# GpSimd takes over one multiply of the attention softmax, and TensorE waits for it at the fourth transpose

### What does this kernel compute?

```python
def _sink_softmax(s, sink):
    sink_b = jnp.broadcast_to(sink.astype(jnp.float32), s.shape[:-1] + (1,))
    pr = jax.nn.softmax(jnp.concatenate([s, sink_b], axis=-1), axis=-1)
    return pr[..., :-1]

def _swa_sample(q, kk, vv, sink):
    ...
    sc = jnp.einsum('btkgd,bskd->bkgts', q, kk,
                    preferred_element_type=jnp.float32) * (HEAD_DIM ** -0.5)
    pr = _sink_softmax(sc, sink.reshape(N_KV_HEADS, GROUP)[None, :, :, None, None])
    o = jnp.einsum('bkgts,bskd->btkgd', pr.astype(vv.dtype), vv)
```

### What does the change do?

The multiply of the sample block's probabilities leaves VectorE and becomes a GpSimd instruction. VectorE's reciprocal now raises a semaphore that GpSimd waits for and that VectorE itself waits for in place of the one before; GpSimd raises another, and TensorE waits for it ahead of the fourth transpose of the first half of each block.

```diff
+        inverse_ready, sample_ready = sem("inverse_ready"), sem("sample_ready")
...
@@ GpSimd, ahead of its wait for the gates
+            for j in range(KC):
+                pool.wait_ge(inverse_ready, j + 1)
+                o = 25 * (j % 2) + 15
+                pool.tensor_scalar(psm[:, j % 2, 0:192], psm[:, j % 2, 0:192], st[:, o + 4:o + 5], None, ALU.mult).then_inc(sample_ready, 1)
             pool.wait_ge(gate_ready, 1)
...
@@ TensorE, transposed(j)
                     for blk in range(4):
+                        if n == 0 and blk == 3:
+                            pe.wait_ge(sample_ready, j + 1)
                         src = psm[:, j % 2, P * n:P * n + P] if blk == 3 else pp[:, 2 * (j % 2) + n, P * blk:P * blk + P]
...
@@ VectorE, probabilities(j)
                 link(nc.vector.tensor_tensor(acc, acc, es, ALU.add))
-                link(nc.vector.reciprocal(acc, acc))
-                nc.vector.tensor_scalar(psm[:, j % 2, 0:192], psm[:, j % 2, 0:192], acc[:, 4:5], None, ALU.mult)
+                nc.vector.reciprocal(acc, acc).then_inc(inverse_ready, 1)
+                v.wait_ge(inverse_ready, j + 1)
                 for h in range(2):
```

### What did one profiled run look like?

The page is one execution under the profiler, slowest core; times in us unless marked ns, Lnnn a source line. Parts: engine busy times, 40 slices in busy tenths (PEclk is TensorE's granted clock), DMA queues, the critical chain, the costliest instruction groups (busy, mean ns, idle before and its releaser), DMA issues.

```text
span 1498.6 us, 23059 instructions
## 1 busy us (share of the span) xinstructions
PE 1455.8 (97%) x7942; PEld 1275.7 (85%) x7942; DVE 1209.5 (81%) x1448; ACT 1007.1 (67%) x1271; POOL 34.9 (2%) x62
## 2 busy tenths in 40 slices
PE   6999999999998999999999999999999999999996
PEld 6999999999977888888888888888888888888776
DVE  6745555458776799999999999999989999999886
ACT  5533333356684777877877877777787777787673
POOL 2000000000000000000000000000000000000000
PEclk9999999999999999999999999999999999999998
DMA  9434444435502899999999999999999999999941
GB/s 351 170 142 159 146 144 148 161 127 183 190 30 92 319 373 391 366 388 388 356 400 377 344 418 381 370 388 377 372 391 373 381 375 388 393 364 399 368 158 36
DMA packets 66051, 437.59 MB, mean 292 GB/s; under 512 B 8483, under 2 KB 11171, under 8 KB 14928
## 3 DMA queue, kind: packets, MB, share of 16 engines
q1 hardware_dynamic: 62816, 426.77, 73.9%
q0 software_dynamic: 2768, 9.89, 2.6%
q10 hardware_dynamic: 416, 0.26, 0.1%
HBM read 428.11 MB, written 8.77 MB: 292 GB/s over the span
## 4 chain that ended last, share of the span: by engine, by line
PE 91%; DVE 6%; ACT 1%; issue 1%; DMA 1%; SPq 0%; POOL 0%; DVEq 0%; ACTq 0%
PE PS L693 88%; PE PS L1050 2%; DVE s_Sl L1125 1%; DMA s_raw<-in_w_trunk 1%; DVE s_Al L1138 1%; PE PS L1015 0%; DVE s_rstd L1134 0%; ACT s_Sh L420 0%; DVE s_hT L1159 0%; DVE s_xT L1210 0%; DVE s_st L1357 0%; DVE s_G L1299 0%; DVE s_Al L1130 0%; ACT s_sq L432 0%; DVE s_G L1372 0%
## 5 line engine op out<-in xcount | busy, mean ns | idle before, releaser
L1125 DVE TENSOR_TENSOR s_Sl<-s_raw,s_Sh 128x1024 fp32r<-128x1024 f32 x798 | 938.6, 1220 | 129.8 <-ACT s_Sh L420 127.2
L420 ACT ACTIVATE s_Sh<-s_raw 128x1024 fp32r<-128x1024 f32 x798 | 799.8, 1052 | 223.2 <-PE PS L693 222.5
L693 PE MATMUL PS<-s_Sh,s_Ah 128*128 128x512 f32 x1344 | 529.5, 394 | 1.2 <-DVE s_Al L1130 1.2
L693 PE MATMUL PS<-s_Sh,s_Al 128*128 128x512 f32 x1344 | 523.8, 390 | 0.0
L693 PE MATMUL PS<-s_Sl,s_Ah 128*128 128x512 f32 x1344 | 523.2, 389 | 0.0
L693 PE MATMUL PS<-s_Ah,s_Sh 128*128 128x320 f32 x1008 | 315.9, 313 | 6.0 <-DVE s_Al L1138 3.0
L693 PE MATMUL PS<-s_Al,s_Sh 128*128 128x320 f32 x1008 | 312.8, 310 | 0.0
L693 PE MATMUL PS<-s_Ah,s_Sl 128*128 128x320 f32 x1008 | 312.7, 310 | 0.0
L693 PEld LDWEIGHTS PS<-s_Sh,s_Al 128*128 128x128 f32 x1344 | 252.3, 188 | 53.2
L693 PEld LDWEIGHTS PS<-s_Sh,s_Ah 128*128 128x128 f32 x1344 | 252.4, 188 | 52.1 <-issue 1.4
L693 PEld LDWEIGHTS PS<-s_Sl,s_Ah 128*128 128x128 f32 x1344 | 252.5, 188 | 50.5
(11 more groups left out here) (189 smaller groups left out, 575.4 us busy)
## 6 DMA issues: line engine op xcount, KB each, us to landing
s_raw<-in_w_moe SPq DMA_DIRECT2D x336, 1024.0 KB, 6.5
s_raw<-in_w_trunk SPq DMA_DIRECT2D x63, 1024.0 KB, 4.8
y_dram<-s_G POOLq DMA_DIRECT2D x3, 512.0 KB, 4.0
s_xT<-in_xT SPq DMA_DIRECT2D x2, 640.0 KB, 15.3
out_yT<-s_hT SPq DMA_DIRECT2D x4, 320.0 KB, 2.4
s_G<-in_x_rows SPq DMA_DIRECT2D x2, 512.0 KB, 5.6
rows_dram<-s_G SPq DMA_DIRECT2D x2, 512.0 KB, 2.8
s_G<-y_dram SPq DMA_DIRECT2D x2, 512.0 KB, 7.4
```

The lines of the kernel that those rows point to most:

```text
L420: nc.scalar.activation(Sh[:, q % NSPL, o:o + UNIT // 2], raw[:, q % NRAW, o:o + UNIT // 2], ACT.Copy).then_inc(hi_ready, 1)
L693: return nc.tensor.matmul(out, w, m, start=start, stop=stop, **kw)
L1125: last = nc.vector.tensor_tensor(Sl[:, q % NSPL, o:o + UNIT // 2], raw[:, q % NRAW, o:o + UNIT // 2], Sh[:, q % NSPL, o:o + UNIT // 2].bit ...
```

### What were the times without the change?

| | before |
|---|---|
| time, median of 3 runs | 1500.55 us (1498.97 to 1501.4) |
| profiled execution: time | 1500.33 us |
| its span | 1498.6 us |
| TensorE matmul busy | 1455.8 us (97%) |
| VectorE busy | 1209.5 us (81%) |
| ScalarE busy | 1007.1 us (67%) |
| GpSimd busy | 34.9 us (2%), 62 instructions |
| granted TensorE clock, mean | 0.994 |
| chain that ended last | PE 91%, DVE 6%, ACT 1%, issue 1%, DMA 1% |

### Faster or slower?

Change in run time: +0.13%.

The changed kernel took 1501.69 us, the median of 20 executions (1499.66 to 1504.18), beside 1500.08 us for the kernel before, also of 20 (1497.72 to 1501.4). The ratio is 1.0013, with a 95% interval of 1.0007 to 1.0019: slower by 1.05 to 2.85 us, less than 0.2%. The profiled execution itself took 1501.04 us, with a span of 1499.3 us.

What follows compares the result with a forecast made beforehand. TensorE was taken to pace the whole span, with VectorE and ScalarE almost full in the attention stage. Weighing a 1.2 us gain against an even chance of the lock's 1502.1 us gave 1500.0 us, within 1498.0 to 1502.8.

Steps and rivals of the forecast that it cites:

- What the removal is worth: Attention stage, VectorE loses a multiply: 0.1 us gained in five blocks and 0.24 us in three, some 1.2 us.
- GpSimd has room: Attention stage: GpSimd's multiply takes 0.34 us, 0.45 us with semaphore hops, before the fourth transpose at 1.05 us.
- The lock between the two engines: SBUF, attention stage: GpSimd waits out VectorE's four multiplies, costing 0.2 us in eight blocks, 1502.1 us; one chance in two.
- the gain (1499.3 us): The forecast with only the attention stage's saving of some 1.2 us and no lock cost.
- A microsecond in this stage is one at the end: Short attention stage: each microsecond saved there was taken as one off the kernel's end.

### Why was the prediction wrong?

The prediction said 1500.0 us and no change; the kernel was slower by 0.13% (0.07 to 0.19), 1501.69 us. That lies in its range, and it is so small a change that the prediction would have called it none (it calls 1502.1 us no change). But it is on the other side of the kernel before, clear of the noise.

The main cause, and the reason why no gain is left: GpSimd's multiply runs beside VectorE's multiplies and slows them by more than VectorE was relieved of. With the multiply left out altogether the attention stage shrank by 1.12 us; with GpSimd doing it, the stage grew by 0.57 us. GpSimd's part is thus a price of 1.69 us, and it comes by way of VectorE: its multiplies took 423 and 358 ns on average in place of 348 and 281. Another 0.66 us comes from the first row gather, an indirect DMA 50 us later, which starts late because GpSimd's program has grown by eight instructions, be they multiplies or memsets.

- *What the removal is worth.* Forecast 1.2 us, of 1.9 us at most (eight multiplies of 0.24 us), because ScalarE was almost full. Measured 1.12 us, and without the multiply ScalarE is busy for all of the stage's middle 18 us and alone on the chain there. This step was right, and so was its reason.
- *GpSimd has room.* Forecast a multiply of 0.34 us, carried on from two casts, and a product in time for the fourth transpose. It took 0.92 us, and 0.76 us when it ran while VectorE read PSUM, so the line through the casts was short by more than half even there. TensorE still didn't wait: with GpSimd multiplying constants at the same moment and nobody waiting for it, the stage was as long, 31.30 us against 31.19. The conclusion held with a wrong size.
- *The lock between the two engines.* This is the step that failed. It was given one chance in two, as a rule by which GpSimd would stand back until VectorE's four multiplies were over and the fourth transpose would come 0.2 us later, 1502.1 us. The contention is there, but it fell on VectorE, the engine that sets the stage: two of its four multiplies in a block took 0.16 us more each, from start to start, 0.32 us together against the 0.24 us saved. That 1502.1 us is near the measured time is luck: the mechanism priced isn't the one at work. The point of 1500.0 us was then put between this and the gain (1499.3 us), nearer to the gain than their middle, 1500.7 us.
- How the two engines hindered each other: in one block after the change GpSimd ran from 418.20 to 419.13 us. The VectorE multiply begun 0.06 us ahead of it kept its 0.35 us. Of the two begun inside that time, the first also ended inside it (418.41 to 418.86 us) and the second 0.14 us after it (418.78 to 419.27 us), each some 0.16 us longer than before; GpSimd's own took 0.16 us longer too (0.92 against 0.76 us). The Trainium skill, SBUF — State Buffer, "Who interferes with whom", says that a VectorE instruction in a 2-port mode contends with GpSimd, that whoever issues first has the shared ports for its whole instruction, and that the other is fully blocked. The trace agrees for the multiply that came first and differs for the one that started and ended inside GpSimd's; no row names the mode that VectorE's multiplies ran in. That page's lock lasts for one instruction; the prediction had let GpSimd wait for four.
- *A microsecond in this stage is one at the end.* The prediction had nothing else move. Not foreseen: 50 us later the first row gather came later and put 0.66 us on the chain. It has nothing to do with the multiplies. The kernel before with eight one-column memsets added to GpSimd's program, 150 us ahead, showed the same late gather, with 1.81 us against 1.08 for the GpSimd instruction that starts the gather, and took 1.0010 (1.0001 to 1.0020) of the time before. With 40 more instructions in the changed kernel that instruction was back at 1.12 us.

Together 0.57 + 0.66 = 1.23 us, 1.0008, inside the interval of the measured ratio. Not settled: the share of the gather in the time over many executions. It is read from single profiles, and in one execution TensorE's matmuls, at half clock for longer, ended after the gather anyway. The times alone can't weigh the two: the kernel before with the late gather took 1.0010 (1.0001 to 1.0020), the changed kernel without the gap 1.0006 (0.9996 to 1.0016). That eight added instructions bring the late gather was shown; how they do it stays open. A packet of an instruction queue lies just ahead of the longer GpSimd instruction, but it begins 0.7 to 0.9 us after the gap of 0.43 us has ended, so what GpSimd waits for in the gap isn't shown.

### What carries over to other kernels?

Before work goes from VectorE to GpSimd, look at what VectorE does at that moment: beside its SBUF multiplies GpSimd's took 0.92 us and cost VectorE 0.32 us a block, beside reductions from PSUM 0.76 us and nothing. Take the price of a GpSimd operation from a row of that operation, since a multiply by a per-partition scalar wasn't on the line of the casts. And where a program grows by a few instructions, look through the rest of the trace for what it shifts: an otherwise unchanged instruction much later can come onto the chain.

### What was unexpected of the hardware?

- GpSimd's float32 multiply of 128 x 192 by a per-partition scalar took 0.76 us beside VectorE's reductions from PSUM, which kept their 0.68 us, where a cast of 128 x 128 took 0.29 us.
- Contention of GpSimd and VectorE in SBUF appeared as a stretch of both: each of the two VectorE multiplies that started during GpSimd's took some 0.16 us longer, and so did GpSimd's. The first of them ended well before GpSimd's did.
- Eight instructions more in GpSimd's program, multiplies or one-column memsets, put a gap of 0.43 us ahead of the first row gather and 0.7 to 0.8 us on its descriptor instruction, in four of four profiles, and a packet of the instruction queue q14 lay ahead of that instruction in each; without them, or with 48 more, there was none of the three in three of three. The changed kernel has no packet more of that queue than the kernel before, 20 in each profile; one lies at another place.
- In the routing TensorE idled for 2.7 us, and around the end of that its granted clock fell to half, 1.2 GHz, in six of seven profiles, at a moment and for a spell that differed; the seven-microsecond stretch at the gather had a mean clock of 0.76 in one profile and 0.52 in another. In the seventh it stayed full until after the gather.
